# Second norm and second attention's projections re-ordered, in a two-layer decoder trunk

**Profiler page.** How to read it: one execution, slowest core, us unless ns; L and a number is a source line. 1 busy time by engine, 2 the same in 40 slices (tenths; PEclk the granted TensorE clock), 3 DMA queues, 4 the chain that set the end, 5 groups by cost and what they waited for, 6 DMA issues and landing times.

```text
span 1512.9 us, 20275 instructions
## 1 busy us (share of the span) xinstructions
PE 1474.3 (97%) x7521; PEld 1243.6 (82%) x7526; DVE 1185.8 (78%) x915; ACT 989.5 (65%) x818; POOL 40.1 (3%) x41
## 2 busy tenths in 40 slices
PE   8999999999999999999999999999999999999996
PEld 7998778888788778888888888888888888888885
DVE  4689775555744589988888888898898888978997
ACT  4565544444455467778777777777778678767764
POOL 3000100000000010000000000000000000000020
PEclk9999999999999999999999999999999999999998
DMA  9642489455543249999999999999999999999992
GB/s 340 207 148 89 134 314 345 167 189 208 174 153 132 91 156 413 403 407 378 392 377 372 391 368 377 402 371 366 408 372 365 401 385 353 403 393 362 384 400 113
DMA packets 152968, 461.58 MB, mean 305 GB/s; under 512 B 7424, under 2 KB 30144, under 8 KB 152929
## 3 DMA queue, kind: packets, MB, share of 16 engines
q1 hardware_dynamic: 147056, 439.45, 77.4%
q0 software_dynamic: 5872, 21.61, 4.0%
HBM read 444.71 MB, written 16.32 MB: 305 GB/s over the span
## 4 chain that ended last, share of the span: by engine, by line
PE 90%; DVE 6%; ACT 2%; issue 1%; DMA 0%; SPq 0%; DVEq 0%; ACTq 0%
PE ps L1488 87%; PE ps L1969 2%; DVE w_lo L903 1%; ACT w_hi L587 1%; DVE stat L979 0%; PE ps L1947 0%; DVE t_both L909 0%; DVE xn L1007 0%; PE ps L1590 0%; DVE xn L987 0%; DMA xn<-in_x_dram 0%; DVE xn L994 0%; ACT arena L622 0%; ACT arena L643 0%; PE ps L1525 0%
## 5 line engine op out<-in xcount | busy, mean ns | idle before, releaser
L903 DVE TENSOR_TENSOR w_lo<-raw,w_hi 128x2048 fp32r<-128x2048 f32 x240 | 541.0, 2286 | 71.6 <-ACT w_hi L587 71.3
L1488 PE MATMUL ps<-w_hi,t_both 128*128 128x512 f32 x1744 | 558.3, 392 | 5.1 <-ACT arena L603 2.9
L587 ACT ACTIVATE w_hi<-raw 128x2048 fp32r<-128x2048 f32 x240 | 452.3, 1915 | 118.1 <-PE ps L1488 98.8
L1488 PE MATMUL ps<-spare,t_both 128*128 128x512 f32 x2016 | 469.5, 390 | 0.0
L1488 PEld LDWEIGHTS ps<-spare,t_both 128*128 128x128 f32 x2016 | 377.3, 188 | 78.0
L903 DVE TENSOR_TENSOR spare<-raw,spare 128x2048 fp32r<-128x2048 f32 x168 | 378.6, 2287 | 71.0 <-ACT spare L587 70.0
L1488 PEld LDWEIGHTS ps<-w_hi,t_both 128*128 128x128 f32 x1744 | 327.5, 188 | 73.9 <-issue 3.3
L587 ACT ACTIVATE spare<-raw 128x2048 fp32r<-128x2048 f32 x168 | 318.3, 1916 | 46.3 <-PE ps L1488 22.8
L1488 PE MATMUL ps<-w_lo,t_both 128*128 128x512 f32 x872 | 339.4, 389 | 0.0
L1488 PE MATMUL ps<-t_both,w_hi 128*128 128x256 f32 (+1 forms) x992 | 241.6, 325 | 4.8 <-DVE w_lo L1120 1.7
L1488 PEld LDWEIGHTS ps<-w_lo,t_both 128*128 128x128 f32 x872 | 163.9, 188 | 32.8
(11 more groups left out here) (232 smaller groups left out, 737.6 us busy)
## 6 DMA issues: line engine op xcount, KB each, us to landing
raw<-in_moe_w_in_dram SPq DMA_DIRECT2D x224, 1024.0 KB, 7.7
raw<-in_moe_w_down_dram SPq DMA_DIRECT2D x112, 1024.0 KB, 8.5
raw<-in_ffn_w_in_dram SPq DMA_DIRECT2D x22, 1024.0 KB, 5.3
raw<-in_even_w_in_dram SPq DMA_DIRECT2D x17, 1024.0 KB, 12.0
raw<-in_odd_w_qkv_dram SPq DMA_DIRECT2D x12, 1024.0 KB, 5.1
raw<-in_ffn_w_down_dram SPq DMA_DIRECT2D x11, 1024.0 KB, 5.3
rows_by_slot<-arena POOLq DMA_DIRECT2D x1, 8704.0 KB, 34.4
raw<-in_even_w_out_dram SPq DMA_DIRECT2D x6, 1024.0 KB, 5.0
```

Of the source, the lines that this page charges most:

```text
L587: act.activation(cut_hi[cut_slot(n)], raw[:, n % RAW, :], ACT.Copy).then_inc(hi_done, 1)
L903: dve.tensor_tensor(cut_lo[slot], raw[:, n % RAW, :], cut_hi[slot].bitcast(F32), ALU.subtract).then_inc(lo_done, 1)
L1488: return pe.matmul(o, a, b, start=start, stop=True, skip_group_check=True)
```

**Timings so far.**

- median of 3 runs: 1516.02 us (1515.78 to 1518.98)
- profiled execution: time, span: 1514.67 us, 1512.9 us
- PE busy: 1474.3 us (97%)
- DVE busy: 1185.8 us (78%)
- ACT busy: 989.5 us (65%)
- mean granted TensorE clock: 0.996
- PE busy in 205 to 393 us (FFN): 185.64 of 188
- PE busy in 393 to 403 us (second norm): 7.19 of 10, of it 2.6 on turns of x and 3.8 on products on zeros
- PE busy in 403 to 486 us (second attention): 78.82 of 83
- PE busy in 520 to 1513 us (second half of layer 1, experts): 976.49 of 993

**Computes.**

```python
# layer 0
h = even_mixer(x, ...)                                   # attention (8 heads) and SSD, one output projection
x = layer_norm(ALPHA * x + h, ln_mix_g[0], ln_mix_b[0])
g, u = split(x @ ffn_w_in); f = (silu(g) * u) @ ffn_w_down   # FFN = 2816
x = layer_norm(ALPHA * x + f, ln_ffn_g[0], ln_ffn_b[0])  # "the second norm"
# layer 1
q, k, v = split(x @ odd_w_qkv)                           # 1024 -> 3 x 1024
h = dilated_attention(q, k, v, rel_bias) @ odd_w_out     # 16 heads, "the second attention"
x = layer_norm(ALPHA * x + h, ln_mix_g[1], ln_mix_b[1])
logits = x @ w_router                                    # top 2 of 8 experts
x = layer_norm(ALPHA * x + moe_swiglu(...), ln_ffn_g[1], ln_ffn_b[1])
```

**Change tried.**

- The last two FFN down steps are interleaved on PE by token tile: tile 0 of both is finished first, then tile 1. The loop over FFN steps on PE has one round fewer and its last round is written out. ScalarE and VectorE cut the third unit of each FFN step at the end of the step and not ahead of its gate.
- The second norm goes on tile by tile: tile 0 is turned and cut (`turn_tile`, `tile_hi`, `tile_lo`) while tile 1 is normed. The table for the root is loaded ahead of the norm.
- The first block of keys is projected with tokens as rows (kind `"r"`, into `k_rows`), one tile at a time, and then turned by 8 transposes (`turn_keys`) and copied (`turned_keys`).
- In the second attention, pieces of q (bank 0) and of v (both banks) leave PSUM ahead of a `hi`; PE waits for one bank at a time. In the first attention `project_evac(7)` comes one unit earlier. The wait on v stands behind the logits and the turn of its step.
- The routing reads its logits in PSUM, without a copy, and makes the sum of the two masks in one instruction.
- The numbers and places of zero products change at several waits.

```diff
-        ODD = [("k", 1024), ("q", 0), ("v", 2048), ("k", 1536), ("q", 512), ("v", 2560)]
+        ODD = [("r", 1024), ("q", 0), ("v", 2048), ("k", 1536), ("q", 512), ("v", 2560)]
...
+            def tile_hi(t, half):
+                n = 2 * t + half
+                act.wait_ge(tr_ps, TR_BEFORE[4] + n + 1)
+                act.activation(mT_hi[:, 4 * half:4 * half + 4, t * P:t * P + P], ps[:, 4 + n, :]..., ACT.Copy).then_inc(tr_hi, 1)
+            def turned_keys():
+                act.wait_ge(kr_ps, 1)
+                for b in range(2):
+                    act.activation(kT_o[:, 2 * b:2 * b + 2, :], ps[:, 6 + b, :]..., ACT.Copy).then_inc(k_sb, 1)
...
-                if u == 16:
+                if u == 15:
                     project_evac(7)
...
             with rounds(act, (FFN_STEPS - 1) // 2, {unit: 6, a_c: 2}):
                 for buf in (1, 0):
                     hi()
-                    hi()
                     ffn_silu()
                     hi()
                     ffn_linear()
                     ffn_hi(buf)
-            hi()
-            hi()
-            norm_root(1, 0)
-            norm_root(1, 1)
-            transposed_hi(4)
+                    hi()
+            root_table(1)
+            for t in range(TT):
+                norm_root(1, t)
+                for half in range(2):
+                    tile_hi(t, half)
+                if t == 0:
+                    hi()
...
             for u in range(2 * len(ODD)):
+                out = u // 2 - 1 if u >= 2 and u % 2 == 0 else None
+                early = {"q": (0,), "v": (0, 1)}.get(ODD[out][0], ()) if out is not None else ()
+                late_banks = tuple(b for b in range(2) if b not in early)
+                if early:
+                    project_evac(len(EVEN) + out, early)
                 hi()
-                if u >= 2 and u % 2 == 0:
-                    project_evac(len(EVEN) + u // 2 - 1)
+                if out is not None and late_banks:
+                    project_evac(len(EVEN) + out, late_banks)
+                if u == 3:
+                    turned_keys()
...
             with rounds(dve, (FFN_STEPS - 1) // 2, {unit: 6, s_c: 2, t_c: 2, own: 2}):
                 for buf in (1, 0):
                     lo()
+                    ffn_sum()
                     lo()
-                    ffn_sum()
                     ffn_gate()
+                    act_lo(a_sb, buf)
                     lo()
-                    act_lo(a_sb, buf)
-            lo()
-            layer_norm(1, residual(1))
-            transposed_lo(4)
+            layer_norm(1, residual(1), inside=lambda: tile_lo(0, 0))
+            tile_lo(0, 1)
+            tile_lo(1, 0)
             lo()
+            tile_lo(1, 1)
...
-            mine(dve.tensor_copy(lg[:, 0, :], ps[:, 0, 0:TT * NE]))
-            settle()
+            logits = ps[:, 2, 0:TT * NE].rearrange("p (t e) -> p t e", t=TT)
...
-            mine(dve.tensor_tensor(L(6), L(2), L(3), ALU.add))
-            settle()
-            dve.tensor_copy(L(7), L(6)).then_inc(rt_dve, 1)
+            dve.tensor_tensor(L(7), L(2), L(3), ALU.add).then_inc(rt_dve, 1)   # now ahead of the difference of the maxima
...
+            def turn_tile(t):
+                for half in range(2):
+                    pe.wait_ge(x_new, 2 * TT + 2 * t + half + 1)
+                    for c in range(4):
+                        col = 512 * half + c * P
+                        ins = pe.transpose(ps[:, 4 + 2 * t + half, c * P:c * P + P], xn[:, t, col:col + P], ident)
+                    ins.then_inc(tr_ps, 1)
+            def turn_keys():
+                pe.wait_ge(proj_sb, pieces_by[len(EVEN)])
+                for c in range(4):
+                    for t in range(TT):
+                        ins = pe.transpose(ps[:, 6 + c // 2, ...], k_rows[:, t, c * P:c * P + P], ident)
+                ins.then_inc(kr_ps, 1)
...  in project:
-                                pe.wait_ge(proj_sb, pieces_by[n - 1 if bank_of(n - 1) == b0 else n - 2])
+                                same = bank_of(n - 1) == b0
+                                pe.wait_ge(proj_sb, pieces_by[n - 1] - 1 if same else pieces_by[n - 2])
...
+                            if kind == "r" and k == 0:
+                                pe.wait_ge(tr_lo, TR_BEFORE[4] + 2 * j + half + 1)
...
-            ffn_down(0, last=True)
-            turn_x(4, TT)
+            ffn_up()
+            ffn_down(0)
+            ffn_up()
+            held = []
+            for buf in (1, 0):
+                pe.wait_ge(aT_l, t_c.up())
+                held.append(arrive())
+                for half in range(2):
+                    ins = down_rows(buf, held[-1], 0, half)
+                    if buf == 0:
+                        ins.then_inc(wout_ps, 1)
+                if buf == 1:
+                    down_rows(1, held[0], 1, 0)
+            down_rows(1, held[0], 1, 1).then_inc(w_used, 1)
+            down_rows(0, held[1], 1, 0).then_inc(wout_ps, 1)
+            down_rows(0, held[1], 1, 1).then_inc(w_used, 1)
+            pass_time(6, 2)
+            turn_tile(0)
...
                 if s == 0:
-                    pe.wait_ge(proj_sb, pieces_by[len(EVEN) + 1])
-                if s == 2:
-                    pe.wait_ge(proj_sb, pieces_by[len(EVEN) + 2])
-                if s == G8:
-                    pe.wait_ge(proj_sb, pieces_by[-2])
+                    pe.wait_ge(k_sb, 2)
+                if s in (0, 1):
+                    pe.wait_ge(proj_sb, pieces_by[len(EVEN) + 1] - (2 if s == 0 else 0))
+                if s in (G8, G8 + 1):
+                    pe.wait_ge(proj_sb, pieces_by[-2] - (2 if s == G8 else 0))
...
+                if s == 2:
+                    pe.wait_ge(proj_sb, pieces_by[len(EVEN) + 2])
                 if s >= 2:
                     values(s - 2)
             def with_projection(u, part):
+                if (u - UNITS_EVEN, part) == (0, 0):
+                    pass_time(1, 6)
+                if (u - UNITS_EVEN, part) == (0, 1):
+                    pass_time(1, 4)
+                    turn_tile(1)
+                    pass_time(1, 2)
+                if (u - UNITS_EVEN, part) == (3, 0):
+                    turn_keys()
```

More of the change, by code:

```diff
@@ L215, in trunk @@
         work_o = area(14336, 2048)
+        k_rows = area(14336, TT * 512).rearrange("p (t c) -> p t c", t=TT)
         mix_o = area(4096, TT * D).rearrange("p (t c) -> p t c", t=TT)
@@ L299, in trunk @@
         ln_seq = sem("ln_seq")
+        kr_ps = sem("kr_ps")
+        k_sb = sem("k_sb")
         s_act = sem("s_act")
@@ L340, in trunk @@
         CONV_BLOCKS = [2, 3, 0, 1]
-        ODD = [("k", 1024), ("q", 0), ("v", 2048), ("k", 1536), ("q", 512), ("v", 2560)]
-        PIECES = {"v": 2, "z": 2, "k": 2, "q": 4, "x": 2}
+        ODD = [("r", 1024), ("q", 0), ("v", 2048), ("k", 1536), ("q", 512), ("v", 2560)]
+        PIECES = {"v": 2, "z": 2, "k": 2, "r": 2, "q": 4, "x": 2}
         pieces = [PIECES[k] for k, _ in EVEN + ODD]
@@ L351, in groups @@
                     + [(1, list(range(r + h, r + h + 2))) for h in range(0, 8, 2)]]
-        TR_BANKS = [[4, 5, 6, 7], [4, 5], [0, 1, 4, 5], [4, 5, 0, 1], [4, 5, 6, 7], [2, 3], [4, 5], [4, 5, 6, 7]]
+        TR_BANKS = [[4, 5, 6, 7], [4, 5], [0, 1, 4, 5], [4, 5, 0, 1], [4, 5, 6, 7], [0, 1], [4, 5], [4, 5, 6, 7]]
         TR_BEFORE = [sum(len(b) for b in TR_BANKS[:n]) for n in range(9)]
         TR_CHUNK = [0, 8, 0, 0, 0, 0, 4, 0]
-        OUT_BANKS = [[2, 3, 6, 7], [0, 1, 2, 3], [0, 1, 2, 3]]
-        PAUSES = {0: [(3, 6), (3, 6), (3, 2)], 3: [(4, 0), (2, 9), (2, 0)], 4: [(6, 3), (0, 14), (2, 0)]}
+        OUT_BANKS = [[2, 3, 6, 7], [0, 1, 2, 3], [2, 3, 0, 1]]
+        PAUSES = {0: [(3, 6), (3, 6), (3, 2)], 3: [(4, 0), (2, 9), (2, 0)]}
         Y_BANKS = [[4, 5], [0, 1]]
@@ L374, in bank_of @@
         def bank_of(n):
+            if n >= len(EVEN):
+                return 2 * ((n + 1) % 2)
             return 2 if n in (len(EVEN) - 2, len(EVEN) - 1) else 2 * (n % 2)
@@ L594, in transposed_hi, with project_evac @@
                     act.activation(mT_hi[:, c:c + 2, :], ps[:, b, :].rearrange("p (c s) -> p c s", c=2), ACT.Copy).then_inc(tr_hi, 1)
-            def project_evac(n):
+            def tile_hi(t, half):
+                n = 2 * t + half
+                act.wait_ge(tr_ps, TR_BEFORE[4] + n + 1)
+                act.activation(mT_hi[:, 4 * half:4 * half + 4, t * P:t * P + P], ps[:, 4 + n, :].rearrange("p (c s) -> p c s", c=4),
+                               ACT.Copy).then_inc(tr_hi, 1)
+            def turned_keys():
+                act.wait_ge(kr_ps, 1)
+                for b in range(2):
+                    act.activation(kT_o[:, 2 * b:2 * b + 2, :], ps[:, 6 + b, :].rearrange("p (c s) -> p c s", c=2), ACT.Copy).then_inc(k_sb, 1)
+            def project_evac(n, banks=(0, 1)):
                 kind, c0 = (EVEN + ODD)[n]
@@ L599, in project_evac @@
                 act.wait_ge(w_used, units_by[n])
-                for b in range(2):
+                for b in banks:
```

(65 more changed lines are left out.)

**Estimate beforehand.** The prediction took PE to bound the kernel. Its terms, 2.8 (norm and keys) + 3.3 (q) + 0.9 (v) + 0.7 (z) + 0.4 (routing) = 8.1 us, less one microsecond, gave 1509.0 us, range 1505.5 to 1513.5.

**After the run.** The kernel needs nearly the same time, 0.21% less.

| | before | after |
|---|---|---|
| median of 15 runs, us | 1516.02 (1515.32 to 1519.14) | 1513.67 (1512.16 to 1515.31) |
| profiled execution: time, span | 1514.67, 1512.9 | 1512.28, 1510.3 |
| ratio of times | | 0.9979, 95% interval 0.9971 to 0.9986 |

By the ratio the kernel is 0.21% faster, 3.2 us; by the medians 2.4 us. The forecast was 7 us.

A forecast was written before the change was run, and what follows sets the result against it.

The forecast's parts named there:

- the term for z's evacuation: PE's wait for z at L603: of 2.9 us, 0.7 counted as won, because the earlier evacuation pushes a cut back.
- The prediction's case for a slower kernel: Early evacuations delay `hi` and `lo`, about 2 us at four places; late-ending zeros 1 us each; 1517 us; slower: chance 0.05.
- the waits for q, 3.3 us, and for v, 0.9 us, vanish: Second attention: bank 0 leaves PSUM before the cut during PE's 2.7 us of other products; 3.3 and 0.9 us won.
- The one microsecond taken off for the end of the attention: Second attention's end: it waits on VectorE and ScalarE chains that may not move with PE; one microsecond off the gain.
- The norm and the keys by tiles: Second norm and keys: keys end 16.9 us after PE's last down product, before 20.8; 3.9 won, transposes cost 1.1, net 2.8.
- The routing chain: Routing: its chain loses a copy and an addition, 0.4 us won.
- The added zero products lie in waits: 0: Zero products added on PE fall inside waits, so they cost and win nothing: 0 us.

**Why the prediction was wrong.**

The forecast was 1509.0 us, 7 us faster, with a range of 1505.5 to 1513.5; the kernel took 1513.67 us, faster by 2.4 (3.2 by the ratio). The direction was right and the size was not. The main cause is one line that was counted as a small gain: ScalarE takes z, a projection of the first attention's stage, out of PSUM one turn of its loop earlier. With that line alone put back the changed kernel took 1506.64 us beside 1517.57 for the kernel before, 0.9928 of it and not 0.9979; the kernel before with that line alone added took 1524.33 us, 1.0043 of it.

- **The step that failed is the term for z's evacuation.** Of the 2.9 us that PE had waited for z the prediction counted 0.7 as won, "because the earlier evacuation pushes a cut back". The line lost 6.5 us by the second of these ratios and 7.7 by the difference of the first two; in the traces PE took 7.4 and 7.5 us more for the stage with it. The cut that it pushes back was named, but not asked what stands behind it. ScalarE waited 8.5 us for PE in front of the evacuation, with the next unit's `hi` behind; VectorE waited 9.4 us for that `hi`, with the differences of the SSD's decays behind its `lo`; PE waited 5.3 us for the differences. With the same early evacuation placed behind the `hi` the kernel took 1507.93 us (0.9938). The prediction's case for a slower kernel priced such a chain at "about 2 us at each of four places"; it came at one place only, and at 7.
- **The forecast that the waits for q, 3.3 us, and for v, 0.9 us, vanish** held. The early evacuations of q did stand in front of a `hi` there too, and ScalarE waited 3.7 and 1.1 us for PE at them; PE waited for neither of the two `hi`. With both sides of those hand-overs put back (and z's evacuation late in both kernels) the stage took 4.35 us more. The one microsecond taken off for the end of the attention was too much; that end gave back 0.5.
- **The norm and the keys by tiles** were forecast at 2.8 us net and gave 2.1, from the two timelines: PE was 5.6 us behind the old kernel at the last down steps and 3.5 at the point where the first logits could start. In the trace the first product on keys came 3.9 us behind the last down product and tile 1's 9.7 us behind it, not 3.0 and 8.7. No run tried this term by itself.
- **The routing chain**, forecast at 0.4, gave 0.5 by the two traces; no run tried it by itself. **"The added zero products lie in waits: 0"** was wrong for the zeros ahead of it: before, PE idled 1.7 us there and ran the gather at 0.55 to 0.60 of the clock; with four zeros more it idled 0.3 us and kept 1.00, 1.1 us won. With z's line put back and these zeros cut from 14 to 8 the idle time was 1.7 us, the clock 0.50 in the middle of the gather, and the gather 5.11 us long instead of 3.84.
- **Not in the sum at all:** at the FFN's start PE had waited 1.5 us for a `lo`, and in the changed kernel that wait is gone. The `hi` of the FFN's third unit began 8.4 us behind PE's first FFN product there, before 14.0, which fits the new order of cuts in the FFN. No run tried this term by itself; it is read from the two traces.

The wins behind 168 us, by how far PE stood behind or ahead of the old kernel, are 1.4 (FFN), 2.1 (norm and keys), 4.1 (attention, its end included), 0.5 (routing chain) and 1.1 (zeros ahead of the gather), 9.2 of the 9.6 us seen, against 7.4 forecast for that part before the discount. The rest is not explained. With z's line put back the kernel was 10.9 us faster by the ratio, where 7 were forecast; with the line, 3.2. So two errors of opposite sign lie in the forecast, and that the direction came out right is in part luck: 2.5 us of the wins, the FFN's and the zeros', were not forecast, about as much as the kernel gained.

One thing that looked like a cause was not: behind the stall the clock stood at 0.50 for 6 us, which I priced at 2.6 us. With 22 zeros in the stall the clock stayed at 1.00 there and the kernel took 1514.91 us, ratio 0.9983 against 0.9979. PE gained 2.1 us and then waited 2.1 us for ScalarE, which was 7.3 us late either way. The clock fell behind that second wait, to 0.50 in 152 to 154 us, and took back some 1.6 us, so this run shows that the zeros bought nothing and not what a kernel without any such spell would take.

**What to carry to other kernels.**

An instruction moved forward in a queue doesn't only start earlier; it blocks all behind it until its own data is there. Before moving one, look up when its releaser is done (here 8.5 us later) and walk what follows it: the next engine's wait, and what is queued behind that. The same move cost nothing in the second attention, where ScalarE waited 3.7 us with a `hi` behind it and PE waited for nothing. Zeros against the clock pay where PE itself is what the stage waits for (1.3 us at the routing) and not where another engine sets the pace (nothing in the stall).

**What the runs showed of the hardware.**

- Short waits can already bring the clock to 1.2 GHz. Ahead of the routing, with 1.7 us of idle time behind eight zero products, it stood at 0.50 in 540 to 542 us, and in the kernel before, with 1.7 us behind ten, at 0.60 and 0.55 in 544 to 548 us; after 0.3 us of idle time behind fourteen it stayed at 1.00 in five kernels. Not each such wait did: the 1.8 us wait at 159.7 to 161.5 us of the kernel before was followed by 1.00, while the changed kernel with z's evacuation put back late had 0.88 and 0.78 in 160 to 170 us around the same wait. The length of the wait alone does not tell: a wait of 0.3 us was followed by 0.68 and 0.50 in 528 to 532 us of the kernel with eight zeros, and by 1.00 in the one with fourteen, though the two are the same up to there. The Trainium skill ("TensorE: Matmul & The Clock Gate", section "What's actually happening") puts it that "the default state is throttled, and activity releases the throttle"; the routing rows agree: with PE busy again behind the wait it went from 0.50 in 540 to 542 us to 0.90 in 542 to 544 us and 1.00 in 544 to 552 us.
- Products on bf16 zeros kept the clock up through 4.7 us in which nothing else ran on PE (1.00 in 132 to 144 us), where the kernel that idled there had 0.95 and then 0.50.
- The stall was 5.32 us long in both traces that had it without zeros, of two different kernels, while the whole runs of either spread over 3 us.
